# Attention in passes of 512 queries, with three score buffers, one accumulator bank and one bank for side work

## The edit

A unit is now 128 keys against 512 queries, and two successive units (two tiles of keys) share a score buffer of two banks and one exponential of 1,024 columns. There are three such buffers (banks 0 to 5), one accumulator bank (6), and one bank (7) for every piece of side work. A head has four passes, so there are 32 hand-overs. The side plan counts groups over the whole attention and is spaced anew; the transposes of the latent tiles for the halo queries move from the last head's side work to that of heads 4 to 6; the first tiles of the output projection are cut into four parts of two matmuls. Buffers in SBUF are laid out again to fit (the value tiles are 66 columns apart, not 128).

```diff
-        NP = CH // 1024
-        NT_ALL = 8 * NP * NKT
+        NP = CH // 512
+        NU = 8 * NP * NKT
+        NG = -(-NU // 2)
+        NPT = len(PT)
         HB = NKT // 16
+        PE_PIECES = ("tr", "kv", "kt", "q", "qss", "mss", "mk", "mks", "mv", "ct", "hqp", "hs", "hp", "hd", "hv", "on", "c")
+
+        def group_of(h):
+            return -(-h * NP * NKT // 2)
+
+        def group_units(g):
+            return range(2 * g, min(2 * g + 2, NU))
...
             for kb in range(NKB):
-                put(6 * kb, "kv", kb)
-                put(6 * kb + 4, "kn", kb)
-                put(6 * kb + 8, "kt", kb)
+                n = put(max(7 * kb, made), "kv", kb)
+                made = put(max(n + 4, turned), "kn", kb)
+                turned = put(made + 3, "kt", kb)
+            done = 0
             for qi in range(nqb):
-                put(24 * qi + 11, "q", qi)
-                put(24 * qi + 17, "qss", qi)
-                put(24 * qi + 28, "qn", qi)
+                n = put(max(23 * qi + 11, done), "q", qi)
+                n = put(n + 4, "qss", qi)
+                done = put(n + 10, "qn", qi)
...
-            for h in range(8):
-                ahead = side_plan(h + 1)
-                for p in range(NP):
-                    for t in range(NKT):
-                        i = (h * NP + p) * NKT + t
-                        Q = i // NKT
-                        yield ("qk", h, i)
-                        if t == 3 and Q >= 1:
-                            yield ("pv", h, i - 3)
-                        if i >= 2 and (t != 2 or Q == 0):
-                            yield ("pv", (i - 2) // (NP * NKT), i - 2)
-                        yield from ahead.pop(p * NKT + t, [])
-                        if t == 1 and Q >= 1:
-                            yield ("out", (Q - 1) // NP, Q - 1)
-                for _, steps in sorted(ahead.items()):
-                    yield from steps
-            for i in (NT_ALL - 2, NT_ALL - 1):
-                yield ("pv", 7, i)
+            ahead = {}
+            for h in range(1, 9):
+                ahead.update(side_plan(h))
+            u = 0
+            for g in range(NG + 2):
+                if g < NG:
+                    yield ("qk", 2 * g // (NP * NKT), g)
+                started = u
+                while u < min(2 * g - 2, NU) and (u % NKT or u == started):
+                    yield ("pv", u // (NP * NKT), u)
+                    u += 1
+                yield from ahead.pop(g, [])
+                if u > started and u % NKT == 0 and u < NU:
+                    yield ("out", (u - 1) // (NP * NKT), u // NKT - 1)
+            assert u == NU and not ahead
...
-        last_in = {6: None, 7: None}
+        last = None
         for step in attention_steps():
+            if step == ("out", 7, 8 * NP - 1):
+                break
             what = step[0]
-            if what in ("kv", "mk", "hqp") or (what == "ct" and step[2] % 2 == 0) or step in (("hs", 8, 0), ("hp", 8, 0)):
-                side_bank[step] = 6
-            elif what in ("tr", "kt", "q", "qss", "mss", "mks", "mv", "hd", "hv") or what == "ct" or step == ("hs", 8, 8):
-                side_bank[step] = 7
+            if what not in PE_PIECES and what != "c0" or what in ("hs", "hp") and step[2] % 8 or what == "c":
+                continue
+            side_before[step] = last
+            last = {"hs": lambda: ("hw", 8, step[-1] // 8), "hp": lambda: ("hn", 8), "c0": lambda: ("c",) + step[1:]}.get(what, lambda: step)()
+
+        def side_ready(pe, step):
+
+            last = side_before[step]
+            if last is None:
...
+        ACC3 = ps[6].rearrange("p (j c) -> p j c", c=128)
+
+        def pe_tr(pe, Q, bank):
             pe.wait_ge(o_nrm.s, o_nrm.at(Q))
-            for j in range(4 * half, 4 * half + 4):
-                ins = pe.transpose(bank.bitcast(BF16)[:, j % 4 * 128:j % 4 * 128 + 128], ONT3[:, Q % NP * 8 + j, :], IDENT)
-            ins.then_inc(tr_mm.s, tr_mm.tick(Q, half))
+            for j in range(4):
+                ins = pe.transpose(bank.bitcast(BF16)[:, j * 128:j * 128 + 128], ONT3[:, Q % NP * 4 + j, :], IDENT)
+            ins.then_inc(tr_mm.s, tr_mm.tick(Q))
...
-                    i = step[2]
-                    t, q0 = i % NKT, (i // NKT) % NP * 1024
-                    if i == 0:
+                    g = step[2]
+                    if g == 0:
                         pe.wait_ge(p_v.s, p_v.at(NKB - 1))
                         pe.wait_ge(p_kt.s, p_kt.at(NKB - 1))
                         pe.wait_ge(side.s, side.at("qss", 0, nqb - 2))
-                    elif i % (NP * NKT) == 0:
-                        pe.wait_ge(side.s, side.at("kt", h, NKB - 1))
-                        pe.wait_ge(side.s, side.at("qss", h, nqb - 1))
-                    if i >= 2:
-                        pe.wait_ge(ex.s, ex.at(i - 2))
-                    for half in range(2):
-                        ins = pe.matmul(ps[2 * (i % 2) + half], lhsT=kt[0:96, t * 128:(t + 1) * 128],
-                                        rhs=qt[0:96, q0 + 512 * half:q0 + 512 * (half + 1)], start=True, stop=True)
-                    ins.then_inc(qk.s, qk.tick(i))
+                    if g >= 3:
+                        pe.wait_ge(ex.s, ex.at(g - 3))
+                    for u in group_units(g):
+                        hu, p, t = u // (NP * NKT), u // NKT % NP, u % NKT
+                        if u and u % (NP * NKT) == 0:
+                            pe.wait_ge(side.s, side.at("kt", hu, NKB - 1))
+                            pe.wait_ge(side.s, side.at("qss", hu, nqb - 1))
+                        ins = pe.matmul(ps[2 * (g % 3) + u % 2], lhsT=KT[hu % 2][0:96, t * 128:(t + 1) * 128],
+                                        rhs=QT[hu % 2][0:96, 512 * p:512 * p + 512], start=True, stop=True)
+                    ins.then_inc(qk.s, qk.tick(g))
                 elif what == "pv":
-                    i = step[2]
-                    t, Q = i % NKT, i // NKT
-                    pe.wait_ge(ex.s, ex.at(i))
-                    for j in range(8):
-                        if t == 0 and Q >= 1 and j % 4 == 0:
-                            pe.wait_ge(acc_out.s, acc_out.at(Q - 1, j // 4))
-                        elif i == 0 and j == 0:
-                            pe.wait_ge(b_init.s, b_init.at("v", 7))
-
-                        ins = pe.matmul(acc3(j // 4)[:, j % 4, 0:65], lhsT=PT[i % 4][:, 128 * j:128 * j + 128], rhs=vv3[:, t, 0:65],
-                                        start=(t == 0 and j % 4 == 0), stop=(t == NKT - 1 and j % 4 == 3))
-                    ins.then_inc(pv.s, pv.tick(i))
+                    u = step[2]
+                    t, Q = u % NKT, u // NKT
+                    pe.wait_ge(ex.s, ex.at(u // 2))
+                    if u == 0:
+                        pe.wait_ge(b_init.s, b_init.at("v", 7))
+                    elif t == 0:
+                        pe.wait_ge(acc_out.s, acc_out.at(Q - 1))
+                    for j in range(4):
+
+                        c = 512 * (u % 2) + 128 * j
+                        ins = pe.matmul(ACC3[:, j, 0:65], lhsT=PT[u // 2 % NPT][:, c:c + 128], rhs=VV3[h % 2][:, t, 0:65],
+                                        start=(t == 0 and j == 0), stop=(t == NKT - 1 and j == 3))
+                    ins.then_inc(pv.s, pv.tick(u))
...
-                    act.wait_ge(qk.s, qk.at(i))
-                    if i >= 4:
-                        act.wait_ge(pv.s, pv.at(i - 4))
-                    b = 2 * (i % 2) * 512
-                    act.activation(out=PT[i % 4], in_=psum[:, b:b + 1024], func=AF.Exp).then_inc(ex.s, ex.tick(i))
+                    g = step[2]
+                    act.wait_ge(qk.s, qk.at(g))
+                    if g >= NPT:
+                        act.wait_ge(pv.s, pv.at(2 * (g - NPT) + 1))
+                    b, n = 1024 * (g % 3), 512 * len(group_units(g))
+                    act.activation(out=PT[g % NPT][:, 0:n], in_=psum[:, b:b + n], func=AF.Exp).then_inc(ex.s, ex.tick(g))
...
+                    dve.tensor_copy(out=OC3, in_=ACC3[:, :, 0:65]).then_inc(acc_out.s, acc_out.tick(Q))
+                    dve.wait_ge(acc_out.s, acc_out.at(Q))
                     dve.reciprocal(out=DEN, in_=OC3[:, :, 64]).then_inc(o_rec.s, o_rec.tick(Q))
                     dve.wait_ge(o_rec.s, o_rec.at(Q))
```

More of the change, by code:

```diff
@@ L204, in _write @@
         KN3 = bf(4 * 96).rearrange("p (t c) -> p t c", c=96)
[L205 to L206 removed]
+        DEN = f32(4)
+        QRB = f32(qb_sizes[0])
+        words(468)
         nt_end = regs[0][0]
@@ L285, in _write @@
         vv_o = regs[0][0]
-        VV3 = [bf(NKT * 128).rearrange("p (t c) -> p t c", c=128) for _ in range(2)]
+        CKT = bf(NKT * 128).rearrange("p (t c) -> p t c", c=128)
+        VV3 = [bf(NKT * 66).rearrange("p (t c) -> p t c", c=66) for _ in range(2)]
         QT = [bf(NOWN) for _ in range(2)]
-        QRB = f32(qb_sizes[0])
         RKA = [arena[:, lp_o:lp_o + 4 * NKT], f32(4 * NKT)]
```

(125 more changed lines are left out.)

112 lines of the change are left out of this document (47 added, 65 removed).

## The computation

```python
D_MODEL, BATCH, SEQ, MLA_HEADS = 1024, 2, 8192, 8
QK_NOPE, QK_ROPE, V_DIM, Q_LORA, KV_LORA = 64, 32, 64, 256, 128

def mla_attention(proj, cos, sin, q_a_norm, w_uq, kv_a_norm, w_ukv, q_norm, k_norm):
    c_q = rms_norm(proj[..., OFF_CQ:OFF_CKV], q_a_norm)
    c_kv = rms_norm(proj[..., OFF_CKV:OFF_KR], kv_a_norm)
    q = (c_q @ w_uq).reshape(B_, S_, 8, 96)
    kv = (c_kv @ w_ukv).reshape(B_, S_, 8, 128)
    ...  # k = [k_nope | shared k_rope]; q and k are normalised, then rotated
    s = einsum('bhqd,bhkd->bhqk', q_blk, kh) * 96 ** -0.5
    p = softmax(s, axis=-1)
    o = einsum('bhqk,bhkd->bhqd', p.astype(vh.dtype), vh)

def hybrid_layer(...):
    mixed = concatenate([rms_norm(lru_out, g1), rms_norm(mla_out, g2)], axis=-1)
    x = x + mixed @ w_out
    x = x + memory_cross_attention(...)
    ...  # gu = depthwise_conv(rms_norm(x) @ w_up)
    return x + (silu(g) * u) @ w_down
```

## Where the time went without the edit

| | us |
|---|---|
| median of 3 runs (2506.36 to 2622.56) | 2507.82 |
| the profiled execution: its own time | 2504.96 |
| its span, slowest of 8 cores (2493.5 to 2503.3) | 2503.3 |
| PE busy | 1964.5 (78%) |
| ACT (ScalarE) busy | 1869.6 (75%) |
| DVE (VectorE) busy | 1694.3 (68%) |
| first start of an attention exponential | 772.6 |
| last start of one | 1795.2 |

### Its profile

How to read it: one execution, slowest core, us unless ns; L and a number is a source line. 1 busy time by engine, 2 the same in 40 slices (tenths; PEclk the granted TensorE clock), 3 DMA queues, 4 the chain that set the end, 5 groups by cost and what they waited for, 6 DMA issues and landing times.

```text
span 2503.3 us, 52035 instructions; the slowest of 8 cores (2493.5 to 2503.3 us)
## 1 busy us (share of the span) xinstructions
PE 1964.5 (78%) x16921; PEld 1086.8 (43%) x16921; DVE 1694.3 (68%) x3308; ACT 1869.6 (75%) x2339; POOL 517.1 (21%) x535
## 2 busy tenths in 40 slices
PE   3656666764237988898989898998887689999998
PEld 1222222221014555555555555565443345555554
DVE  2799988889886656464646464621345589899996
ACT  3678787788847998999999999999646554444441
POOL 3433333454322212121212121200101011101100
PEclk9778776776557999999999999999989899999999
DMA  7322222240110001000000000034103024324306
GB/s 148 51 38 34 43 34 39 34 55 5 11 34 5 12 9 26 12 9 12 9 12 9 12 10 11 11 89 69 55 1 34 1 36 50 43 24 49 36 13 135
DMA packets 110148, 82.69 MB, mean 33 GB/s; under 512 B 62208, under 2 KB 102656, under 8 KB 109888
## 3 DMA queue, kind: packets, MB, share of 16 engines
q0 software_dynamic: 83056, 46.67, 14.4%
q1 hardware_dynamic: 26832, 32.68, 5.4%
HBM read 117.54 MB, written 8.46 MB: 50 GB/s over the span
## 4 chain that ended last, share of the span: by engine, by line
ACT 35%; PE 30%; DVE 16%; issue 14%; DMA 2%; POOL 1%; ACTq 1%; DVEq 1%; SPq 0%; POOLq 0%
ACT arena L1525 30%; PE psum L1311 9%; PE psum L1325 6%; PE psum L944 4%; DVE arena L1856 3%; DVE arena L1733 3%; PE psum L1099 2%; DMA arena<-w_in 2%; DVE arena L2197 2%; PE psum L1262 1%; PE psum L1242 1%; PE psum L1245 1%; PE psum L959 1%; PE psum L1112 1%; PE psum L1285 1%
## 5 line engine op out<-in xcount | busy, mean ns | idle before, releaser
L1525 ACT ACTIVATE arena<-psum 128x1024 bf16<-128x1024 f32 x1024 | 986.2, 1023 | 31.5 <-PE psum L1099 26.1
L1099 PE MATMUL psum<-arena 96*128 96x512 bf16 x2048 | 612.5, 380 | 90.1 <-ACT arena L1525 66.1
L1112 PEld LDWEIGHTS psum<-arena 128*128 128x128 bf16 x8192 | 384.2, 97 | 249.1 <-issue 11.8
L1112 PE MATMUL psum<-arena 128*128 128x65 bf16 x8192 | 413.1, 193 | 4.0 <-DVE arena L2009 2.8
L1311 PE MATMUL psum<-arena 128*128 128x412 bf16 (+1 forms) x1760 | 323.9, 337 | 5.4 <-DVE arena L2197 2.5
L1623 ACT ACTIVATE arena<-psum,arena 128x410 f32<-128x410 f32 (+1 forms) x220 | 150.3, 692 | 231.0 <-PE psum L1311 196.0
L2197 DVE SCALAR_TENSOR_TENSOR arena<-psum,arena 128x410 f32<-128x410 f32 (+1 forms) x440 | 273.6, 641 | 27.1 <-ACT arena L1623 4.1
L944 PE MATMUL psum<-arena 128*128 128x512 bf16 (+1 forms) x1008 | 263.3, 424 | 19.8 <-DVE arena L1704 14.4
L756 POOL TENSOR_TENSOR arena<-arena 128x4 f32<-128x4 f32 x128 | 129.3, 1010 | 575.3 <-DVE arena L1963 575.3
L1311 PEld LDWEIGHTS psum<-arena 128*128 128x128 bf16 x1760 | 169.3, 97 | 146.4 <-issue 14.0
L1099 PEld LDWEIGHTS psum<-arena 96*128 96x128 bf16 x2048 | 136.0, 97 | 168.7 <-issue 154.4
(11 more groups left out here) (249 smaller groups left out, 2786.1 us busy)
## 6 DMA issues: line engine op xcount, KB each, us to landing
arena<-xt POOLq DMA_DIRECT2D x20, 1024.0 KB, 9.7
arena<-w_up POOLq DMA_DIRECT2D x44, 256.0 KB, 5.4
arena<-roots SPq DMA_DIRECT2D x35, 205.0 KB, 3.7
arena<-xt SPq DMA_DIRECT2D x4, 1640.0 KB, 11.4
out<-arena SPq DMA_DIRECT2D x16, 410.0 KB, 9.3
arena<-w_down POOLq DMA_DIRECT2D x22, 256.0 KB, 8.8
arena<-w_in SPq DMA_DIRECT2D x1, 3072.0 KB, 21.6
arena<-w_in SPq DMA_DIRECT2D x1, 2048.0 KB, 15.4
```

What stands on the lines that cost most here:

```text
L1099: ins = pe.matmul(ps[2 * (i % 2) + half], lhsT=kt[0:96, t * 128:(t + 1) * 128], rhs=qt[0:96, q0 + 512 * half:q0 + 512 * (half + 1)], start ...
L1112: ins = pe.matmul(acc3(j // 4)[:, j % 4, 0:65], lhsT=PT[i % 4][:, 128 * j:128 * j + 128], rhs=vv3[:, t, 0:65], start=(t == 0 and j % 4 == ...
L1525: act.activation(out=PT[i % 4], in_=psum[:, b:b + 1024], func=AF.Exp).then_inc(ex.s, ex.tick(i))
```

## Expected

The prediction took ScalarE, with its 1,024 exponentials, to bound the attention. Its terms summed as 2507.8 - 21 + 3 - 2 = 2488 us, range 2474 to 2511.

## Measured

New time over old: 1.0438, so slower.

The changed kernel takes 2615.07 us (median of 4 runs, 2603.0 to 2630.11) against 2507.09 us for the kernel before. The ratio is 1.0438, 95% interval 1.0357 to 1.052. The forecast was 2488 us. Some executions are slow ones, in which the cores of one die or both run at a lower granted clock (2622.56 us is one of the kernel before), and ratios leave them out.

The account below looks back on a forecast made before the run.

Parts of the forecast that it names:

- The exponentials' term does not move: In the attention: ScalarE's 1,024 exponentials keep 1,024 columns each, so their 986.2 us stays the same.
- Two thirds of the idle 31.5 us come back: ScalarE idles 31.5 us ahead of exponentials, 26.1 behind score matmuls; third buffer and quartered output tiles win back -21 us.
- All side work shares one bank, 31 hand-overs: +3 us: TensorE waits more often for VectorE's copy, and 31 instead of 15 accumulator hand-overs have one slot less distance: +3 us.
- the added lead: At the score buffers: the third one gives one more exponential, 0.96 us, of lead, inside which most added waiting stays.
- The strongest way to the other side, 2530 us: TensorE waits 0.4 us more at each of about 112 side pairs of seven heads, its slack not absorbing it: +45 us.
- The tail, -2 us: At the end of the kernel: the tail drains 512 queries rather than 1,024, -2 us.

## Looking back

### Why the prediction was wrong

**The main cause.** The changed kernel is 4.4% slower (2615.07 against 2507.09 us) because VectorE works through the normalisation of a block of 410 queries, about 3 us, while TensorE waits for a read that stands behind it in VectorE's program: of bank 7, now shared by all side work, or of the single accumulator bank. With that block and its wait for a transfer left out for seven heads, and the rest as changed, the kernel took 2524.9 us (2512.98 for the kernel before on that chip): of the 4.4%, 0.55% are left. The operations that this leaves out are VectorE's alone, and VectorE by its load is not what bounds the stage (61.5 us busy of 130 in 1030 to 1160).

Over a third of the loss, by these cores and runs, is the transfer for which the block itself waits. On core 4 of the profiled execution VectorE waited 26.1 us for it and the attention took 1085 us; on core 7 it waited 70.2 us and the attention took 1129 us. The run that kept all of the work and moved four blocks of five two or three groups later, which gives the transfer more time, took 2571.6 us, 43 us less, and its attention took 1079 to 1087 us on every core. The step from there to the kernel without the block, 47 us, is about what the block's five operations cost. That a better place for the block would gain much by itself is not shown: core 4 reached nearly the same with the blocks at their first places, and no run separated place and transfer.

**"The exponentials' term does not move" was wrong, to the good side.** The forecast took 986.2 us for the 1,024 exponentials as fixed by ScalarE. With three score buffers they fill 967.5 us: 13 in a row took 12.02 us where 13 in a row took 12.54 us in the kernel before. From one start to the next it is 0.904 us in over half of the steps, where before it was mostly 0.92 and 0.99 by turns. With two buffers, TensorE could start the scores of a step only when ScalarE had finished two steps back: it waited for that 66.5 us in 357 waits, and with three not once. That ScalarE in turn met such scores a little late is the likely reason for the slower pace. The forecast had one of these waits, of 0.16 us, in its rows and did not use it. Taking the third buffer away again, with the block left out, brought the busy time of the exponentials from 962.8 back to 995.8 us.

**"Two thirds of the idle 31.5 us come back" was wrong in sign.** The third buffer itself does work: taken away from the kernel with the block left out, it cost 48 us (2524.9 to 2572.6 us, ratios 1.0055 and 1.0256), over twice the 21 us that the forecast gave it. But only 9 us of that was idle time (73.2 to 82.1 us); 33 us was the pace of the exponentials. In the changed kernel idle time rose to 153.4 us, 73 us of it in 22 gaps of 2 us or more, longer than the lead of one exponential, and 58 us in 154 gaps under 1 us, where there were 44 such gaps, 18 us, before.

**"All side work shares one bank, 31 hand-overs: +3 us" is the step that failed.** All side work in one bank and twice the hand-overs of one accumulator bank were to cost 3 us, since most of the waiting would stay inside the added lead. It is the term of the forecast that was some forty times too small: TensorE waits 133 us for VectorE, not 11, 122 us more, and ScalarE's idle time grew by as much (29.0 to 153.4 us on that core). Where the forecast gave such a wait a length, it was that of a copy, 0.4 us; it never asked what VectorE has in its program ahead of that copy. VectorE works in program order, as all rows here show: two copies of 0.4 us came 3 us late behind five operations of another step. 22 of the 23 waits of 2 us or more on core 7 end behind this block. By the Trainium skill, page "Perfetto Trace Analysis", section "Tensor Engine Instruction (MATMUL, LD_WEIGHTS)", VectorE, ScalarE and GpSimd are strictly first in, first out; the trace agrees, with the 3.54 us wait for a copy behind the block.

**The transfer behind the block was missed.** The block waits for its roots, which go to DRAM and back. The order gives it ten groups after the sum of squares where it had eleven, and groups are shorter, some 0.92 us. On core 7 VectorE waits 70.2 us in 26 waits for these transfers, where before it waited 57.8 us in 9. The total says little, as one wait in each of seven heads is long in both kernels (56.7 us before, 37.2 us now) and did no harm before; the others were 2 waits, 1.1 us together, and are now 19, together 33 us. With the block 12 groups or more behind, one wait a head is left, 20.3 us in all. The cores of one run show the same: core 4 waits 26.1 us for the roots, TensorE has 16 waits of 2 us or more there, and the core's span is 2557.9 us; core 7 waits 70.2 us, has 23, and takes 2604.3 us. The seven waits that core 4 lacks are those of the key and value projections, 2.3 to 4.0 us each, every one soon after a wait for the roots of 2.3 to 4.2 us.

**The clock multiplies a stall, and the forecast had no such term.** After a gap of 3.5 us TensorE ran at a granted clock of about 0.5, the 1.2 GHz level, for some 4 us: a group then takes 1.30 us (score matmuls start at 1080.57, 1081.88, 1083.17 and 1084.47) in place of 0.92, longer than an exponential. At full clock TensorE catches up instead (score matmuls start at 1065.06, 1065.74 and 1066.41, after a wait). 126 us of the attention passed at half rate on core 7, none in the kernel before on that core (both without the first 8 us). As an estimate, that is 65 to 73 slow pairs of score matmuls: 65 x 0.38 = 25 us of TensorE's time, or a little more. By the Trainium skill, page "TensorE: Matmul & The Clock Gate", section "What's actually happening", an idle array goes to 1.2 GHz and sustained work brings 2.4 GHz back; the rows around 1078 to 1086 agree.

**The strongest way to the other side, 2530 us, had the right place and the wrong size.** It took 0.4 us of waiting for VectorE at each of 112 pairs of side work, 45 us. Waits under 1 us do make 45.8 us on core 7, in 101 waits. They do cost time, too: in the kernel without the block, where nearly only short waits are left (75 us in all), ScalarE idles 73.2 us ahead of its exponentials, not 31.5. That kernel took 2524.9 us, near the 2530 us of this way, which is partly luck, as the faster pace of the exponentials is in the one number and not in the other. What this way lacked are the long waits, 73 us, and the clock behind them.

**The tail, -2 us, did not come out either.** From the last exponential's start to the end of the span it is 2 us less on core 7, but 4.6 us more by the median of the eight cores.

**The sum by core 7:** 122 us more of waiting and 25 us of slow matmuls are 147; the attention grew by 107 us. Against them stand the 66.5 us for which TensorE waited for a score buffer before and no longer does. That makes 80 us, and these rows do not assign the 27 us that are missing.

**What did not cause it by itself.** One more group of distance at the hand-overs did not make the kernel faster (2620.8 us in one run): where the transfers came in time it took 9 to 19 us off the attention, and on the other cores their wait grew to 81 to 90 us. A second side bank, bought with the third buffer, gave nothing (2611.0 us). And moving the latent transposes into heads 4 to 6 costs about 5 us in each of these heads with the block left out (130.2, 129.1 and 130.0 us against 125.7, 124.4 and 125.2), of which head 8 gives back at most 3; that would be most of the 12 us which are left there, but the move was not tried alone.

**Open.** With two score buffers, two side banks and the block left out, the kernel is still 1.78% slower than before. Hand-overs make 17.3 us of TensorE's waits there; side work that follows a key transpose in the next group is the likeliest for the rest, but was not isolated.

### What to carry to other kernels

Before two engines share one more buffer, list what the reading engine has in its program ahead of each read, with its waits for transfers: the wait is as long as that, not as long as the read. A lead of one step (here about 0.92 us) did not hide a long series of waits shorter than it: with 121 waits under 1 us left and almost no others, ScalarE still idled 73.2 us where it had idled 31.5. When a schedule is spaced anew in steps, turn the steps into microseconds again, as a faster step brings a transfer's reader earlier. When one run's cores differ, compare them before trusting an edit: here two cores showed that a gain of 43 us was probably mostly a transfer's. And where TensorE and the engine that it feeds are close to each other (117 and 129 us busy of 130 before the change), price a stall of TensorE twice, once as idle time and again at the slow clock.

### What the runs showed of the hardware that was not expected

ScalarE's exponentials of 128x1024 from PSUM start 0.904 us apart in over half of the steps with three buffers, and mostly 0.92 and 0.99 us apart by turns with two, though a single one is reported at a median of 1035 and 1026 ns: the records overlap, and their mean is no measure of the pace. A single gap of 3.5 us was followed by a granted clock of 0.52 and then 0.63 in two stretches of 4 us, with TensorE busy for 3.98 us of the second; some 49 of the 281 such stretches of the attention lie under 0.9 on that core, and after the first 8 us none did before. The broadcast of the roots, 205 KB, took 3.5 to 5.7 us from issue to landing in the median, by core, in one execution of the changed kernel, and 3.6 to 5.2 us in one of the kernel before (core 7: 5.2 us in both); why the cores differ was not tried.
